# A recurrence scan's order of work: both half products, then both steps, and another order at the turn

## The edit

The order of the three lists. In a level, TensorE does both halves' `forward` and then both halves' `step`, where before the second half ran half a level behind. At the turn of a chunk it does `right_values` and the next chunk's `grams` of both halves, then `turn_keys` and `turn_by_product` of the inputs, and then `right_state`; before, the two turns stood first. `outputs_old`, `solve`, `outputs_values`, `state_values` and `state_solved` take other places between the levels. The value turn stays in level 1. ScalarE's and VectorE's lists follow. The operations themselves, their shapes and their number are the same.

```diff
--- before.py
+++ after.py
@@ -1366,61 +1366,61 @@
         def state_solved(i):
             quads(new, lambda j, d, h: BTOK[HALF[d], j, h, :], solved, ALL, start=never, stop=never)
 
+        pe.wait_ge(prepared)
+        for s in range(2):
+            grams(0, s)
         for i in range(NCH):
-            if i:
-                step(i - 1, 1, 5)
-            pe.wait_ge(prepared)
-            grams(i, 0)
-            if i:
-                right_values(i - 1)
+            more = i + 1 < NCH
             forward(0, i, 1)
-            grams(i, 1)
             if i:
                 pe.wait_ge(tok_read, 2)
             turn_by_product(i, VALUE_BANK, lambda d: vT)
             forward(1, i, 1)
-            step(i, 0, 1)
-            if i:
-                right_state(i - 1)
-            forward(0, i, 2)
-            step(i, 1, 1)
             pe.wait_ge(tok_read)
             if i:
                 outputs_old(i - 1)
+            step(i, 0, 1)
+            if i:
+                solve(i - 1)
+            step(i, 1, 1)
+            forward(0, i, 2)
             forward(1, i, 2)
+            if i:
+                outputs_values(i - 1)
             step(i, 0, 2)
             if i:
-                solve(i - 1)
+                state_values(i - 1)
+            step(i, 1, 2)
             forward(0, i, 3)
-            step(i, 1, 2)
-            if i:
-                outputs_values(i - 1)
             forward(1, i, 3)
-            step(i, 0, 3)
             if i:
                 pe.wait_ge(sa_ready)
             scores_k(i)
+            step(i, 0, 3)
+            if i:
+                state_solved(i - 1)
+            step(i, 1, 3)
             forward(0, i, 4)
-            step(i, 1, 3)
-            if i:
-                state_values(i - 1)
-                state_solved(i - 1)
             forward(1, i, 4)
-            step(i, 0, 4)
             if i:
                 outputs_solved(i - 1)
+            step(i, 0, 4)
+            step(i, 1, 4)
             forward(0, i, 5)
-            step(i, 1, 4)
             forward(1, i, 5)
             step(i, 0, 5)
+            step(i, 1, 5)
+            right_values(i)
+            if more:
+                pe.wait_ge(prepared)
+                for s in range(2):
+                    grams(i + 1, s)
             if i:
                 pe.wait_ge(state_ready)
-            if i < NCH - 1:
+            if more:
                 turn_keys(i)
                 turn_by_product(i, INPUT_BANK, lambda d: bT[d])
-        step(NCH - 1, 1, 5)
-        right_values(NCH - 1)
-        right_state(NCH - 1)
+            right_state(i)
         outputs_old(NCH - 1)
         outputs_values(NCH - 1)
         pe.wait_ge(xt_last, 2)
@@ -1455,21 +1455,21 @@
             for d in range(2):
                 exps(i, d)
         for i in range(NCH):
-            if i:
-                keep_tokens(KTOK, VALUE_BANK)
-                keep_tokens(BTOK, INPUT_BANK)
+            more = i + 1 < NCH
             for lv in range(1, 6):
                 for s in range(2):
                     keep_half_and_turned(i, s)
                     if lv == 1 and s == 0:
                         keep_tokens(VT[i % 2], VALUE_BANK)
-                    if i and lv == 2 and s == 0:
-                        keep_five(rhs_done, rhs_ready, RS1, 0)
-                    if i and lv == 3 and s == 0:
-                        keep_five(sa_done, sa_ready, RS2, 256)
-                    if lv == 5 and i + 2 < NCH:
-                        exps(i + 2, s)
-        keep_five(rhs_done, rhs_ready, RS1, 0)
+                if i and lv == 1:
+                    keep_five(sa_done, sa_ready, RS2, 256)
+                if lv == 5 and i + 2 < NCH:
+                    for d in range(2):
+                        exps(i + 2, d)
+            if more:
+                keep_tokens(KTOK, VALUE_BANK)
+                keep_tokens(BTOK, INPUT_BANK)
+            keep_five(rhs_done, rhs_ready, RS1, 0)
         keep_five(sa_done, sa_ready, RS2, 256)
 
     def rwkv_dve(dve):
@@ -1546,36 +1546,33 @@
         ins.then_inc(prepared.sem, 1)
         for i in range(NCH):
             more = i + 1 < NCH
-            if i:
-                last_update(i - 1, 1)
-            first_update(i, 0)
-            first_update(i, 1)
-            next_update(0, 1)
+            for s in range(2):
+                first_update(i, s)
+            for s in range(2):
+                next_update(s, 1)
             if more:
-                prepare_inputs(i + 1, 0)
-            next_update(1, 1)
-            if more:
-                prepare_inputs(i + 1, 1)
-            next_update(0, 2)
-            next_update(1, 2)
+                for d in range(2):
+                    prepare_inputs(i + 1, d)
+            for s in range(2):
+                next_update(s, 2)
             if more:
                 if i:
                     dve.wait_ge(keys_read)
-                prepare_keys(i + 1, 0)
-            next_update(0, 3)
-            if more:
-                prepare_keys(i + 1, 1).then_inc(prepared.sem, 1)
-            next_update(1, 3)
-            keep_scores_k(0)
-            next_update(0, 4)
-            keep_scores_k(1)
-            next_update(1, 4)
+                for d in range(2):
+                    ins = prepare_keys(i + 1, d)
+                ins.then_inc(prepared.sem, 1)
+            for s in range(2):
+                next_update(s, 3)
+            for h in range(2):
+                keep_scores_k(h)
+            for s in range(2):
+                next_update(s, 4)
             if i:
                 take_state(i - 1)
             last_update(i, 0)
+            last_update(i, 1)
             if i:
                 take_outputs(i - 1)
-        last_update(NCH - 1, 1)
         dve.wait_ge(out_done)
         take_outputs(NCH - 1)
```

## The program it belongs to

```python
def rwkv7_scan(r, w, k, v, kk, b, s0):
    def step(s, inp):
        r_t, w_t, k_t, v_t, kk_t, b_t = inp
        sa = jnp.einsum('bhvk,bhk->bhv', s, kk_t)
        s = s * w_t[:, :, None, :] - sa[..., None] * b_t[:, :, None, :] + v_t[..., None] * k_t[:, :, None, :]
        return s, jnp.einsum('bhvk,bhk->bhv', s, r_t)
    ...
    s, ys = lax.scan(step, s0, xs)

def rwkv_bidir(...):
    for d in range(2):
        s0 = jnp.zeros((bn, B_HEADS, B_HEAD, B_HEAD), jnp.float32)
        y_c, s_c = rwkv7_scan(*rwkv_dir_inputs(prep_c, d), s0)
        y_l, _ = rwkv7_scan(*rwkv_dir_inputs(prep_l, d), s_c)
    ...
```

## Where the time went without the edit

| what | value |
|---|---|
| median of 3 executions | 3196.02 us (3194.56 to 3198.5) |
| the profiled execution's own time | 3183.32 us |
| span of its profile | 3181.6 us, 64297 instructions |
| busy in the whole span | PE 2931.8 us (92%), DVE 1892.1 (59%), ACT 1141.5 (36%), POOL 391.1 (12%) |
| matmuls of the scan (L1269), first to last start | 357.9 to 655.6 us |
| 357 to 657 us: busy | PE 252.02 us, DVE 144.84, ACT 117.69, POOL 24.99; granted clock 0.98 |
| 504 to 528 us, 24 us of it: busy | PE 20.20 us, DVE 12.29, ACT 9.88, POOL 0.98; granted clock 1.00 |

### Profiler output for the unedited kernel

How to read it: one execution, slowest core, us unless ns; L and a number is a source line. 1 busy time by engine, 2 the same in 40 slices (tenths; PEclk the granted TensorE clock), 3 DMA queues, 4 the chain that set the end, 5 groups by cost and what they waited for, 6 DMA issues and landing times. The chain is left out here.

```text
span 3181.6 us, 64297 instructions
## 1 busy us (share of the span) xinstructions
PE 2931.8 (92%) x27902; PEld 2401.7 (75%) x27902; DVE 1892.1 (59%) x3068; ACT 1141.5 (36%) x2054; POOL 391.1 (12%) x276
## 2 busy tenths in 40 slices
PE   6999788879999999999979999989988999988998
PEld 4777567768788887787767787878777787877787
DVE  3134654477555552284478988357867755776954
ACT  4111443344111131134554443226354424545342
POOL 1322000113443400153001000010000000000000
PEclk9999899989999999999999999999988999998999
DMA  8661000021211111111002222222101221210222
GB/s 317 261 226 59 2 4 4 4 87 35 72 59 66 59 61 65 67 54 64 1 1 72 94 92 86 101 85 80 60 4 41 84 95 64 78 42 4 72 88 80
DMA packets 62740, 229.88 MB, mean 72 GB/s; under 512 B 7456, under 2 KB 7968, under 8 KB 62240
## 3 DMA queue, kind: packets, MB, share of 16 engines
q1 hardware_dynamic: 62496, 226.26, 20.0%
HBM read 224.14 MB, written 2.10 MB: 71 GB/s over the span
## 5 line engine op out<-in xcount | busy, mean ns | idle before, releaser
L2723 DVE SCALAR_TENSOR_TENSOR x_all<-arena,vec,x_all 128x512 f32<-128x512 f32 x240 | 180.0, 750 | 10.4 <-ACT arena L2845 3.2
L371 PE MATMUL bank<-h_high_ffn,w_high_ffn 128*128 128x256 f32 (+1 forms) x656 | 169.7, 341 | 7.0 <-POOL ring_low L332 7.0
L371 PE MATMUL bank<-h_low,w_high_ffn 128*128 128x256 f32 (+1 forms) x656 | 169.1, 339 | 0.0
L371 PE MATMUL bank<-h_high_ffn,ring_low 128*128 128x256 f32 (+1 forms) x656 | 167.7, 336 | 0.0
L1993 DVE SCALAR_TENSOR_TENSOR bank<-arena,vec,bank 128x512 f32<-128x512 f32 (+1 forms) x220 | 150.1, 701 | 25.5 <-DVE bank L1991 0.2
L2110 DVE SCALAR_TENSOR_TENSOR arena<-arena,vec 128x512 f32<-128x512 f32 x176 | 132.3, 752 | 24.0 <-ACT arena L2070 18.6
L371 PE MATMUL bank<-h_high_b,w_high_b 128*128 128x512 f32 x320 | 130.3, 407 | 13.8 <-DVE ring_low L2057 7.1
L371 PE MATMUL bank<-h_high_d,w_high_d 128*128 128x512 f32 x336 | 136.1, 405 | 4.3 <-ACT arena L2850 4.3
L371 PEld LDWEIGHTS bank<-h_high_ffn,w_high_ffn 128*128 128x128 f32 x656 | 123.8, 189 | 20.6 <-POOL ring_low L332 7.3
L371 PEld LDWEIGHTS bank<-h_low,w_high_ffn 128*128 128x128 f32 x656 | 125.5, 191 | 13.7
L371 PEld LDWEIGHTS bank<-h_high_ffn,ring_low 128*128 128x128 f32 x656 | 124.0, 189 | 14.3
(11 more groups left out here) (615 smaller groups left out, 7668.7 us busy)
## 6 DMA issues: line engine op xcount, KB each, us to landing
arena<-in_ada_w_dram SPq DMA_DIRECT2D x96, 512.0 KB, 6.1
ring<-in_ffn_up_dram SPq DMA_DIRECT2D x88, 512.0 KB, 3.2
ring<-in_d_branch_dram SPq DMA_DIRECT2D x56, 512.0 KB, 3.2
ring<-in_ffn_down_dram SPq DMA_DIRECT2D x48, 512.0 KB, 3.2
ring<-in_d_in_dram SPq DMA_DIRECT2D x32, 512.0 KB, 3.2
ring<-in_ab_in_dram SPq DMA_DIRECT2D x19, 512.0 KB, 7.6
ring<-in_c_in_dram SPq DMA_DIRECT2D x17, 512.0 KB, 3.3
ring<-in_d_join_dram SPq DMA_DIRECT2D x16, 512.0 KB, 3.2
```

The costliest lines, as they stand in the source:

```text
L371: ins = M.matmul(bank_of(tile % 2 if pair is None else pair, seg), w[:, at], x(k, seg), start=first, stop=last)
L2723: ins = V.scalar_tensor_tensor(y, halves2(cpad[i][:, tap:tap + LAT]), w, y, ALU.mult, ALU.add)
```

## Forecast, written ahead of the run

The prediction took TensorE's order of work, with its waits for VectorE and ScalarE, to set the scan's time. About 1.3 us for each of eleven turns, 14 us, and about 2 us in the first chunk gave 3180 us, 80% range 3167 to 3194.

## On the chip

The kernel now needs 1.0% less time.

The changed kernel took 3161.3 us (median of 4 executions, 3157.2 to 3165.5) against 3195.3 us before, 34 us less; the ratio is 0.9898, 95% interval 0.9875 to 0.9921 (25 to 40 us). The forecast was 3180 us with a range of 3167 to 3194: the right direction, and about half the size.

The account below looks back on a forecast made before the run.

Parts of the forecast that it names:

- 14 us forecast for the turns: At the scan's chunk turns: about 1.3 us net gain for each of eleven turns, 14 us.
- 2 us for the first chunk: In the scan's first chunk, which has no fillers: a gain of about 2 us.
- The mechanism at the turn: At the turn: copies run under the grams, couplings under both turns and the state product; 1.18 and 0.85 us go.
- the sum of the waits that the change removes: TensorE's gaps around the turn: 2.60 us in three gaps, plus 0.28 us before level 1's second forward.
- New waits of 1.55 us: In the levels where fillers are lacking: 0.7 us in level 5, 0.5 at levels 4 to 5, 0.35 elsewhere.
- the halves' common way through the levels: Inside the levels: the other half's step, about 0.23 us, fills part of 0.98 us; both steps closely follow both forward products.

## Afterwards

### Why the prediction was right in direction and too small

The main cause of the gain is the order at the turn of a chunk. A kernel with that order alone, and the levels as before, took 3156.8 us against 3188.8 us for the kernel before and 3152.2 us for the whole change on the same chip: 32 of 36.6 us. TensorE's way from the first step of level 5 to the second forward product of level 1 (without the state product, where that stands there) fell from 8.89 to 6.57 us, 2.3 us in each of eleven turns, 25.5 us; the whole scan, with its first and last chunk, became 26.8 us shorter in the first pair of traces. That is more than the 14 us forecast for the turns and 2 us for the first chunk.

*The mechanism at the turn* was right: the grams ahead of the turns hide VectorE's output copies, for which the key turn waited, and the turns hide the couplings, VectorE's masked copies of the grams, for which the next chunk's first forward product waited. TensorE's listed waits for those two fell from 22.1 us to none between 380 and 620 us. With the grams alone put back behind the turns, the key turn waited for the output copies again (0.72 us idle in its row), the turn took 7.42 us, and the kernel 9 us more than the changed one. So about 0.85 us a turn is the grams' place; the other 1.47 us comes with the last step, its masked copy and the values' product standing ahead of the turns, and with the couplings hidden.

*The step that failed is the sum of the waits that the change removes, 2.88 us a chunk; they were 3.9 us.* The sum took four waits from the idle column: 1.18 us before the key turn, 0.85 us before the next chunk's first forward product, 0.57 us before the last forward product, and 0.28 us before the second one of level 1. The column counts idle time from the modelled end of the matmuls before. From start to start, above the shortest time that the same products take, the four places held 1.25, 0.97, 0.64 and 0.35 us: 3.21 us. Three more waits of 0.17 us each, for VectorE's update behind `solve`, `outputs_values` and `outputs_solved`, and a few under 0.1 us are not listed as idle time at all, 0.7 us together.

The Trainium skill, "Perfetto Trace Analysis", section "Tensor Engine Instruction (MATMUL, LD_WEIGHTS)", says that the profiler estimates a matmul's end and does not observe it. This trace agrees: for the same products, one chunk's busy TensorE time rose from 20.74 to 21.45 us when 2.2 us of waits went out of it, at a granted clock of 1.00 in both.

*New waits of 1.55 us* were forecast, and by the same count 1.7 us of waits are left or new. That the total fits is luck in part, since its terms do not. At level 5 the forecast was 0.7 us and the wait is about 0.35 us: the other half's step, which runs meanwhile, was taken as 0.23 us, and at level 5 a step passes in 0.40 to 0.46 us. From level 4 to 5 it was 0.5 us and is about 0.75 us, elsewhere 0.35 us and is about 0.6 us. So the net was forecast at 2.88 - 1.55 = 1.3 us a chunk and is 3.9 - 1.7 = 2.2 us, nearly all of it from the removed side. The first chunk, put at about 2 us, became 3.4 us shorter in the first pair of traces (to its first step of level 5), and 4.4 us in the second execution of the changed kernel. Against that, TensorE's pauses inside products were longer after than before in the first pair (5.6 against 3.2 us), so the whole is no plain sum of these terms.

*That the halves' common way through the levels costs a little* was nearly right: it is neutral. The levels take 14.82 us before and after, and a kernel with the levels' order alone took 5 us less (ratio 0.9982, 0.9971 to 0.9992), with the waits at the turn unchanged. There the waits mostly moved: those for VectorE behind a step became fewer, and those for ScalarE ahead of a step came.

*What is not shown* is the rest of the measured 34 us beyond the 27 us of the scan. Two executions of the changed kernel differ by 4.5 us in the scan and by 10.6 us outside it, so it needs no cause of its own, but none was tested. Which of the moves behind the 1.47 us pays how much was not taken apart either. The single waits are differences of times in the traces; no run took one of the short ones away by itself.

### What to carry to other kernels

Where matmuls are short and their ends are modelled, price a wait from the start of one product to the start of the next, less the time that the same product takes where nothing holds it and the same kind of work follows; the idle column gave 2.9 us here for 3.9 us, and listed nothing at all for three waits of 0.17 us. At the turn of a loop look for the work of the next turn that needs only the step just made, and put it ahead of work that waits for another engine's copy: that was worth 32 us here, while another order inside the levels was worth 5 us alone. Expect that a new order brings waits of its own: here 1.7 us a chunk were left or new, part of them for ScalarE's copies, for which TensorE had no listed wait between 380 and 620 us before.

### What the runs showed of the hardware

Products of the same number of matmul records, all 64x64, passed at two speeds. With 32 records `solve`, `state_values` and `outputs_values` took 0.47 us from start to start, `right_state` and `outputs_old` 0.82 to 0.87 us where another 64x64 product follows and 1.04 to 1.08 us where a whole-array turn follows. With 16 records a step of levels 1 to 4 took 0.23 us and a step of level 5 0.40 to 0.46 us, where nothing held them. The slow ones write to the half of the partitions that they read from (`HALF[h]` to `HALF[h]`); the fast ones cross all four combinations. That this is the reason was not tested.

TensorE also paused in the middle of a product for up to 1.0 us, with "issue" as the releaser: 3.2 us in 7 pauses before and 5.6 us in 19 after, between 380 and 620 us, and 4.0 us in 9 in the second execution of the changed kernel. The pauses fall at other places in other chunks and vary from one execution to the next; their cause stays open.

Each change from the whole-array turns to the 64x64 products showed about 0.17 us of idle weight load with "issue" as the releaser. The Trainium skill, "TensorEngine Tiling (Array Packing)", section "Key Properties", says that a change of the tiling mode drains the engine; these rows fit it, and no run here tests it. The other way, from a 64x64 product to a whole-array turn, the shortest time to the next start was 0.11 us longer than to another 64x64 product: 0.39 against 0.28 us for a forward product's matmuls, 0.34 against 0.23 us for a step, 0.58 against 0.47 us for a product like `solve`. There are 11 changes each way in a chunk before and after, so their number is no part of the gain.
